# One product per step for the compression of keys and values, and one product per token tile for the gate columns, in a hybrid decoder trunk

**Trace summary.** How to read it: one execution, slowest core, us unless ns; L and a number is a source line. 1 busy time by engine, 2 the same in 40 slices (tenths; PEclk the granted TensorE clock), 3 DMA queues, 4 the chain that set the end, 5 groups by cost and what they waited for, 6 DMA issues and landing times.

```text
span 1530.2 us, 17972 instructions
## 1 busy us (share of the span) xinstructions
PE 1467.6 (96%) x7296; PEld 1197.5 (78%) x7296; DVE 611.6 (40%) x1056; ACT 513.7 (34%) x679; POOL 623.4 (41%) x284
## 2 busy tenths in 40 slices
PE   5899999989999999999999999999899999999998
PEld 5688887767688888878877888777777888888886
DVE  5736356558444454443131455572614212121002
ACT  4312344552343333221132234353514333332112
POOL 1433223113455454455533422322064546464561
PEclk8899999999999999999999999997999999999999
DMA  9532110034165666474332311100031323323221
GB/s 363 182 99 84 56 55 29 1 138 166 55 193 176 192 183 180 148 238 156 104 110 78 120 57 61 50 1 0 19 93 58 108 86 107 88 77 119 89 95 55
DMA packets 185047, 163.21 MB, mean 107 GB/s; under 512 B 16037, under 2 KB 151685, under 8 KB 184965
## 3 DMA queue, kind: packets, MB, share of 16 engines
q1 hardware_dynamic: 183796, 161.83, 33.5%
q10 hardware_dynamic: 1169, 0.25, 0.1%
HBM read 159.96 MB, written 2.10 MB: 106 GB/s over the span
## 4 chain that ended last, share of the span: by engine, by line
PE 78%; issue 8%; DVE 5%; ACT 4%; POOL 2%; DMA 1%; POOLq 1%; DVEq 0%; ACTq 0%; SPq 0%
PE psum L1498 18%; PE psum L1500 18%; PE psum L1499 18%; PE psum L1530 4%; PE psum L1531 4%; PE psum L1533 3%; PE psum L1805 2%; ACT w_hi L698 2%; POOL w_lo L558 1%; PE psum L1539 1%; PE psum L1646 1%; PE psum L1668 1%; PE psum L1468 1%; DVE psum L1020 1%; PE psum L1480 1%
## 5 line engine op out<-in xcount | busy, mean ns | idle before, releaser
L558 POOL TENSOR_TENSOR w_lo<-w_raw,w_hi 128x2048 fp32r<-128x2048 f32 x72 | 332.6, 4619 | 428.1 <-ACT w_hi L698 427.2
L698 ACT ACTIVATE w_hi<-w_raw 128x2048 fp32r<-128x2048 f32 (+2 forms) x104 | 192.8, 1854 | 629.0 <-PE psum L1500 453.7
L1498 PE MATMUL psum<-h_hi,w_hi 128*128 128x512 f32 x928 | 367.5, 396 | 5.3 <-DVE xT L1009 2.4
L1500 PE MATMUL psum<-h_hi,w_lo 128*128 128x512 f32 x928 | 362.2, 390 | 0.0
L1499 PE MATMUL psum<-h_lo,w_hi 128*128 128x512 f32 x928 | 362.0, 390 | 0.0
L1498 PEld LDWEIGHTS psum<-h_hi,w_hi 128*128 128x128 f32 x928 | 174.8, 188 | 42.3 <-issue 4.8
L1500 PEld LDWEIGHTS psum<-h_hi,w_lo 128*128 128x128 f32 x928 | 174.6, 188 | 37.1
L1499 PEld LDWEIGHTS psum<-h_lo,w_hi 128*128 128x128 f32 x928 | 174.7, 188 | 34.9
L574 POOL TENSOR_TENSOR w_lo<-w_raw,w_hi 128x1792 fp32r<-128x1792 f32 (+2 forms) x28 | 112.3, 4012 | 146.4 <-ACT w_hi L698 146.4
L1402 DVE SCALAR_TENSOR_TENSOR fy<-psum,par,fy 128x511 f32<-128x511 f32 x44 | 33.0, 750 | 288.1 <-ACT fy L894 288.1
L1498 PE MATMUL psum<-hid_hi,w_hi 128*128 128x512 f32 x352 | 138.0, 392 | 1.3 <-POOL w_lo L574 1.3
(11 more groups left out here) (266 smaller groups left out, 1948.5 us busy)
## 6 DMA issues: line engine op xcount, KB each, us to landing
w_raw<-in_ffn_up SPq DMA_DIRECT2D x88, 512.0 KB, 4.9
a_raw<-in_ada_w SPq DMA_DIRECT2D x56, 512.0 KB, 4.6
w_raw<-in_w_in SPq DMA_DIRECT2D x48, 512.0 KB, 4.4
w_raw<-in_ffn_down SPq DMA_DIRECT2D x32, 512.0 KB, 4.4
w_raw<-in_w_out SPq DMA_DIRECT2D x16, 512.0 KB, 4.3
a_raw<-in_ada_w SPq DMA_DIRECT2D x6, 1024.0 KB, 7.2
a_tok<-in_ada_w SPq DMA_DIRECT2D x6, 1024.0 KB, 7.8
w_raw<-in_ffn_down SPq DMA_DIRECT2D x16, 384.0 KB, 3.1
```

The costliest lines, as they stand in the source:

```text
L558: g.tensor_tensor(w_lo[:, slot_of(u), :], w_raw[:, slot_of(u), :], w_hi[:, u % HI, :].bitcast(F32), ALU.subtract).then_inc(s_lo, 1)
L698: s.activation(w_hi[:, u % HI, 0:n], w_raw[:, r, 0:n], ACT.Copy).then_inc(s_hi, 1)
L1498: m(ps, l_hi, r_hi, start=first, stop=False)
L1500: return m(ps, l_lo, r_hi, start=False, stop=last)
```

**Timings so far.**

| what | value |
|---|---|
| time, median of 3 runs | 1528.65 us (1527.19 to 1533.46) |
| profiled execution, its own time | 1531.99 us |
| its span | 1530.2 us |
| TensorE matmul busy | 1467.6 us (96%) |
| TensorE weight load busy | 1197.5 us (78%) |
| VectorE busy | 611.6 us (40%) |
| ScalarE busy | 513.7 us (34%) |
| GpSimd busy | 623.4 us (41%) |
| TensorE's share of the chain that ended last | 78% |
| compression (L1646) in that chain | 1% |

**Task.**

```python
def compress(k, pos, w1, w2):
    B, S, G, D = k.shape
    n_cmp = (S - CMP_BLOCK) // CMP_STRIDE + 1
    idx = jnp.arange(n_cmp)[:, None] * CMP_STRIDE + jnp.arange(CMP_BLOCK)[None, :]
    blocks = k[:, idx] + pos[:, None, :]
    flat = blocks.transpose(0, 1, 3, 2, 4).reshape(B, n_cmp, G, CMP_BLOCK * D)
    return jax.nn.silu(flat @ w1) @ w2
...
    k_cmp = compress(kc, cmp_pos[0], cmp_w1[0], cmp_w2[0])
    v_cmp = compress(vc, cmp_pos[1], cmp_w1[1], cmp_w2[1])
...
    m_if = m_if + m_gate_b
    hm = mlstm_chunkwise(mq.reshape(B, S, M_HEADS, M_DIM), mk.reshape(B, S, M_HEADS, M_DIM),
                         m_v.reshape(B, S, M_HEADS, M_DIM), m_if[..., :M_HEADS], m_if[..., M_HEADS:])
```

**Modification.** The weights of the compression are stored with those of the keys and the values side by side, so that each of the 16 steps loads 128 columns and streams all four groups (two of the keys, two of the values), 124 columns. The key sums then stand on partitions 0 to 63 and the value sums on 64 to 127; the halves where keys meet value weights, or values key weights, are not read. The hidden values, and the second weights for them, move to partitions 64 to 127. All 16 steps run after the first step of the first unit. The rows `ib` and `mrow` become one tile of 36 partitions, cleared first, and each of the four token tiles is turned by one product with a 36 by 36 identity.

```diff
-        w1 = place("w1", [P, 2, CB // 2, DH], at=mqk_at + 8192)
+        w1 = place("w1", [P, CB // 2, 2, DH], at=mqk_at + 8192)
...
-        ib, fb, fe, brow = (att.place(n, [MH, T]) for n in ("ib", "fb", "fe", "brow"))
-        mrow = fe
+        gates2 = att.place("gates2", [LOW + MH, T])
+        ib, mrow = gates2[0:MH, :], gates2[LOW:LOW + MH, :]
+        fb, fe, brow = (att.place(n, [MH, T])[:] for n in ("fb", "fe", "brow"))
...
-        hidv = att.place("hidv", [DH, NG, 4, NCP])
+        hidv = att.place("hidv", [P, NG, 4, NCP])
...
-        w2 = att.place("w2", [DH, 2, DH])
+        w2 = att.place("w2", [P, DH])
...
-                        cols = bank[6][:, 0:2 * TT * MH].rearrange("p (i t h) -> p i t h", i=2, t=TT)
-                        s.activation(acol[:, 0], cols[:, 0], ACT.Copy)
-                        s.activation(acol[:, 1], cols[:, 1], ACT.Exp, scale=-1.0).then_inc(s_acol, 1)
+                        cols = bank[6][:, 0:TT * (LOW + MH)].rearrange("p (t h) -> p t h", t=TT)
+                        s.activation(acol[:, 0], cols[:, :, 0:MH], ACT.Copy)
+                        s.activation(acol[:, 1], cols[:, :, LOW:LOW + MH], ACT.Exp, scale=-1.0).then_inc(s_acol, 1)
...
-                v.memset(hidv[:], 0.0)
+                v.memset(gates2[:], 0.0)
+                v.memset(hidv[DH:P], 0.0)
                 v.memset(vcmp[:], 0.0)
+                dve.drain()
...
-                def compress(i):
+                def compress():
 
                     for c16 in range(CB // 2):
                         ab, cc = c16 // (CS // 2), c16 % (CS // 2)
-                        x4 = xab[:, NG * i:NG * (i + 1), ab, :].rearrange("p g (n c) -> p g n c", c=CS // 2)
-                        at = i * NG * NCP
-                        last = m(bank[4][0:DH, at:at + NG * NCP].rearrange("p (g n) -> p g n", g=NG)[:, :, 0:NC],
-                                 w1[:, i, c16, :], x4[:, :, ab:ab + NC, cc],
+                        x4 = xab[:, :, ab, :].rearrange("p g (n c) -> p g n c", c=CS // 2)
+                        last = m(bank[4][:, 0:4 * NCP].rearrange("p (g n) -> p g n", g=4)[:, :, 0:NC],
+                                 w1[:, c16].rearrange("p i d -> p (i d)"), x4[:, :, ab:ab + NC, cc],
                                  start=(c16 == 0), stop=(c16 == CB // 2 - 1))
-                    if i == 1:
-                        last.then_inc(s_hid, 1)
+                    last.then_inc(s_hid, 1)
...
-                    for i, rows in enumerate((ib, mrow)):
-                        for t in range(TT):
-                            last = m(bank[6][:, i * 16 + t * MH:i * 16 + (t + 1) * MH],
-                                     rows[:, t * P:(t + 1) * P], ident[0:MH, 0:MH], start=True, stop=True)
+                    for t in range(TT):
+                        last = m(bank[6][:, t * (LOW + MH):(t + 1) * (LOW + MH)], gates2[:, t * P:(t + 1) * P],
+                                 ident[0:LOW + MH, 0:LOW + MH], start=True, stop=True)
                     last.then_inc(s_col, 1)
...
-                        if kk in (0, 3):
-                            compress(kk // 3)
+                        if kk == 0:
+                            compress()
```

More of the change, by code:

```diff
@@ L491, in _ @@
                 for i in range(2):
-                    sp.dma_start(w1[:, i, :, :], cmp_w1.rearrange("l i (c p) j -> l p i c j", p=P)[l, :, i])\
+                    sp.dma_start(w1[:, :, i, :], cmp_w1.rearrange("l i (c p) j -> l p i c j", p=P)[l, :, i])\
                         .then_inc(s_cw, 16)
@@ L498, in _ @@
                         sp.wait_ge(s_aused, AIN if l == 0 else 2 * AUNITS)
-                        sp.dma_start(w2[:], cmp_w2.rearrange("l i j d -> l j i d")[l]).then_inc(s_cw, 16)
+                        sp.dma_start(w2[:], cmp_w2.rearrange("l i j d -> l (i j) d")[l]).then_inc(s_cw, 16)
                 for u in range(U_OUT, U_UP):
@@ L809, in _ @@
                         act.wait_ge(s_hid, l + 1)
-                        hid_ps = bank[4][0:DH, 0:4 * NCP].rearrange("p (i g n) -> p i g n", i=2, g=NG)
-                        s.activation(hidk[:, :, 0:NC], hid_ps[:, 0, :, 0:NC], ACT.Silu)
+                        hid_ps = bank[4][:, 0:4 * NCP].rearrange("p (i g n) -> p i g n", i=2, g=NG)
+                        s.activation(hidk[:, :, 0:NC], hid_ps[0:DH, 0, :, 0:NC], ACT.Silu)
                         for gr in range(NG):
-                            last = s.activation(hidv[:, gr, :, 0:NC],
-                                                hid_ps[:, 1, gr:gr + 1, 0:NC].broadcast_to([DH, 4, NC]), ACT.Silu)
+                            last = s.activation(hidv[DH:P, gr, :, 0:NC],
+                                                hid_ps[DH:P, 1, gr:gr + 1, 0:NC].broadcast_to([DH, 4, NC]), ACT.Silu)
                         last.then_inc(s_hids, 1)
@@ L820, in _ @@
                         act.wait_ge(s_ib, l + 1)
-                        s.activation(fe[:], fe[:], ACT.Exp, scale=-1.0)
+                        s.activation(fe, fe, ACT.Exp, scale=-1.0)
                         act.drain()
-                        s.activation(fe[:], fe[:], ACT.Ln, bias=ones[0:MH, 0:1]).then_inc(s_ln, 1)
+                        s.activation(fe, fe, ACT.Ln, bias=ones[0:MH, 0:1]).then_inc(s_ln, 1)
                         for t in range(TT):
@@ L1147, in _ @@
                 v.memset(arow[:].bitcast(F32), 0.0)
-                v.memset(hidv[:], 0.0)
+                v.memset(gates2[:], 0.0)
+                v.memset(hidv[DH:P], 0.0)
                 v.memset(vcmp[:], 0.0)
+                dve.drain()
                 dve.wait_ge(s_ift, l + 1)
-                v.tensor_scalar(ib[:], bank[5][0:MH, :], gate_b[:, bass.ds(l, 1), 0:1].rearrange("h a b -> h (a b)"),
+                v.tensor_scalar(ib, bank[5][0:MH, :], gate_b[:, bass.ds(l, 1), 0:1].rearrange("h a b -> h (a b)"),
                                 None, ALU.add)
-                v.tensor_scalar(fb[:], bank[7][0:MH, :], gate_b[:, bass.ds(l, 1), 1:2].rearrange("h a b -> h (a b)"),
+                v.tensor_scalar(fb, bank[7][0:MH, :], gate_b[:, bass.ds(l, 1), 1:2].rearrange("h a b -> h (a b)"),
                                 None, ALU.add)
                 dve.drain()
-                v.scalar_tensor_tensor(out=fe[:], in0=fb[:], scalar=-1.0, in1=fb[:], op0=ALU.mult, op1=ALU.max)
+                v.scalar_tensor_tensor(out=fe, in0=fb, scalar=-1.0, in1=fb, op0=ALU.mult, op1=ALU.max)
                 dve.drain().then_inc(s_ib, 1)
@@ L1256, in gate_scan @@
                     one = ones[0:MH, 0:1].broadcast_to([MH, T])
-                    v.scalar_tensor_tensor(out=fb[:], in0=fb[:], scalar=0.0, in1=fe[:], op0=ALU.min, op1=ALU.subtract)
+                    v.scalar_tensor_tensor(out=fb, in0=fb, scalar=0.0, in1=fe, op0=ALU.min, op1=ALU.subtract)
                     dve.drain()
-                    v.tensor_tensor_scan(brow[:], one, fb[:], 0.0, ALU.mult, ALU.add)
+                    v.tensor_tensor_scan(brow, one, fb, 0.0, ALU.mult, ALU.add)
                     dve.drain()
-                    v.tensor_tensor(ib[:], ib[:], brow[:], ALU.subtract)
+                    v.tensor_tensor(ib, ib, brow, ALU.subtract)
                     dve.drain()
-                    v.tensor_tensor_scan(fb[:], one, ib[:], -3.0e38, ALU.mult, ALU.max)
+                    v.tensor_tensor_scan(fb, one, ib, -3.0e38, ALU.mult, ALU.max)
                     dve.drain()
-                    v.tensor_tensor(mrow[:], brow[:], fb[:], ALU.add)
-                    v.tensor_scalar(arow[0:MH, :], fb[:], -1.0, None, ALU.mult)
+                    v.tensor_tensor(mrow, brow, fb, ALU.add)
+                    v.tensor_scalar(arow[0:MH, :], fb, -1.0, None, ALU.mult)
                     dve.drain()
-                    v.scalar_tensor_tensor(out=arow[LOW:LOW + MH, :], in0=fb[:], scalar=-1.0,
+                    v.scalar_tensor_tensor(out=arow[LOW:LOW + MH, :], in0=fb, scalar=-1.0,
                                            in1=arow[0:MH, :].bitcast(F32), op0=ALU.mult, op1=ALU.subtract)
@@ L1655, in compressed @@
                     for g in range(NG):
-                        m(bank[5][:, 64 + g * DH:64 + (g + 1) * DH], hidv[:, g].rearrange("p r n -> p (r n)"),
-                          w2[:, 1, :], start=True, stop=True)
+                        m(bank[5][:, 64 + g * DH:64 + (g + 1) * DH], hidv[DH:P, g].rearrange("p r n -> p (r n)"),
+                          w2[DH:P, :], start=True, stop=True)
                     for g in range(NG):
                         for half in range(2):
-                            last = m(bank[5][half * DH:(half + 1) * DH, g * NCP:(g + 1) * NCP], w2[:, 0, :],
+                            last = m(bank[5][half * DH:(half + 1) * DH, g * NCP:(g + 1) * NCP], w2[0:DH, :],
                                      hidk[:, g, :], start=True, stop=True)
```

**After the run.** Change in run time: -0.49%.

| | time, median | runs | ratio to before, 95% interval |
|---|---|---|---|
| before | 1528.57 us (1527.19 to 1533.46) | 6 | |
| after | 1522.35 us (1519.8 to 1524.87) | 6 | 0.9951 (0.9936 to 0.9967) |
| after, timed once more beside before at 1527.42 us | 1521.3 us (1519.89 to 1525.46) | 9 | 0.9954 (0.9936 to 0.9972) |

A forecast was written before the change was run, and what follows sets the result against it. TensorE was taken to bound the kernel, its savings coming off the end nearly one for one: 1.9 us from the gate columns plus 0.6 us from the compression, about 2.5 us less, 1526.0 us; range 1516.5 to 1529.5.

The forecast's parts named there:

- The compression's strided columns: Compression: columns eight elements apart set the pace, almost 2 ns each, so 124 take about twice as long; six in ten.
- nearly nothing but one switch between kinds of work: Compression: if the strided stream sets the pace, merging saves only one switch between kinds of work, 0.3 us a layer.
- The alternative: Compression: load or issue sets the pace, wide records stay near 117 ns, 7.5 us in all, about 1519; at most four in ten.
- The gate columns are the sure part: Turning of gate rows: eight of sixteen matmul records go, about 118 ns each, some 0.9 us a layer, 1.9 us in all.
- The clearing of the new tile on VectorE: Clearing before the gate rows are turned: the added VectorE work fits into the 11.69 us that it waits there.

**Why the prediction was right, and where its sum was short.**

The main cause of the measured gain of 6.1 us (mean of 15 executions against 34) is the gate part, the turning of the gate rows to columns by four products a layer instead of eight: with that part alone changed the kernel gained 4.2 us, about half as TensorE time (2.1 us at equal clock) and half as a higher mean granted clock (0.9888 against 0.9868). At equal clock means that 0.67 us is taken out for each microsecond of withheld clock, which is (1 - mean granted clock) x span; a fit over all executions gave the 0.67. With the compression alone merged, the gain was 1.6 us at equal clock, and no change of the clock that could be told from chance.

- *The compression's strided columns, and not its loads, set its pace, so that records of double width take double time and almost nothing is won.* Right, and shown: with the moving columns stored side by side instead of eight elements apart, and nothing else changed, the wide records (matmuls with 124 columns) went from 225 to 111 ns apart and the narrow ones (62 columns) from 114 to 60 ns. The Trainium skill (SBUF — State Buffer, section "Door 1: The DMA port swizzle", the paragraph on SBUF cachelines) says that each access that crosses to a new 16-byte line pays a penalty, so that four f32 elements are the free stride; the trace agrees in that a stride of eight elements cost 1.9 to 2.0 times the contiguous columns, and no other stride was run.
- *From the compression nearly nothing but one switch between kinds of work, 0.3 us a layer.* Slightly small: 0.6 us a layer in the trace, 0.8 us by runs at equal clock.
- *The alternative, 3.8 us a layer if wide records kept the narrow ones' 117 ns, to which six chances in ten for the strided pace left at most four.* It fell, and more thoroughly than the prediction thought: with the columns side by side two narrow runs take 4.16 us and a wide one 3.73 us, so the merging wins only 0.4 us a layer in this stretch there too.
- *The gate columns are the sure part, 0.9 us a layer, 1.9 us in all.* The step that was mis-sized. Their own time was right (1.89 to 1.02 us a layer in the chain, 2.1 us in all at equal clock), but the term was taken for the whole effect. With that part alone the kernel gained 4.2 us. What was left out is the clock granted behind these products; the wait for ScalarE's copies behind them stayed at 0.44 us. With the eight products of the kernel before made twice the kernel lost 11.5 us instead of the 3.6 us that their records take, and the mean clock fell from 0.9868 to 0.9809. In the profile the lower level (0.50) began within 2 us of them in both layers and lasted 17 us in the first and 3 us in the second. The Trainium skill (TensorE: Matmul & The Clock Gate, section "What's actually happening") says that the clock gate is set by how busy TensorE has been recently and that activity releases the throttle; the trace agrees in that the two falls of the kernel before in its second attention, from 1.00 to 0.50, came after 1.28 us of idle TensorE and after the gate columns with their wait.
- *The clearing of the new tile on VectorE fits into the time that VectorE waits there.* Right: 10.93 us of waiting remain of 11.69 us.

So 2.5 us were expected, 1526.0 us (from 1528.65 us it is 1526.15); 6.1 us came, 3.7 us of them as time at equal clock and 2.4 us as clock. That the range of 1516.5 to 1529.5 us held the measured 1522.35 us is partly luck: it reached so low for another reason, the compression at a pace of 117 ns, which did not come.

What stays open: in which executions the clock falls. The changed kernel also had one profiled execution with a fall just ahead of the gate columns and another 9 us behind them, and the changed kernel with the compression's columns stored side by side had a mean clock of only 0.9870 in its four executions. That the gate columns bear on the clock rests on the doubling and on the part alone, not on any single trace. The number of these products, their few columns and the length of the stretch changed together, so which of them counts is not shown, and no run only shifted the work in time. At equal clock the doubling cost 5.2 +- 0.9 us, more than the 3.6 us of its records; the 1.6 us between them are not explained.

**What to carry to other kernels.**

Before merging narrow products into a wide one, compare a record's spacing with that of records that have the same load and contiguous columns (114 against 60 ns here): if it is longer, the stream sets the pace, the merged record only takes as long as its parts, and the layout is what should change. Contiguous columns gave more than the whole change, about 7 us at equal clock: 7.3 us on the changed kernel (four executions), 7.1 us on the kernel before (a single one). And on an engine that is busy 96% of the time, price a stretch of small products together with the clock behind it: look at the granted clock in the microseconds that follow, in several executions, since one may show nothing.

**What the runs showed of the hardware.**

- An f32 product's moving columns eight elements apart cost almost twice the time of contiguous ones: 114 against 60 ns a record with 62 columns and a 64-column load, 225 against 111 ns with 124 columns and a 128-column load.
- On contiguous columns the spacing of f32 products went with the loaded columns: 111 ns with 124 moving columns and 112 ns with 4, both with a 128-column load, and 60 ns with 62 moving columns and a 64-column load.
- Sixteen more small records a layer, 1.8 us by the timeline, cost 5.7 us a layer, 3.1 us of it with the lower mean clock (0.9809 against 0.9868).
- A microsecond of withheld clock costs 0.67 us in this kernel, by the fit over 81 executions; the spread of 1524.88 to 1536.68 us within the 15 runs of the kernel before is mostly that (85% of its variance goes with the withheld clock).
